# Sample attention in pairs on alternating column groups, and an earlier first row tile

## The diff under test

Samples are taken two at a time. The products of a pair are issued alternately, on two groups of 32 columns, in one step. A half of the samples takes 28 units in place of 36, a pair's steps start six units after those of the pair before, and the first row step of the schedule is 16 units earlier (`FIRST_ROW` 48 for 64), which puts the first projection step at unit 64. The loads of the last two samples' values are queued ahead of those of the output weights, and the refill of the gain rows for the sample tile (`grow`) moves from step (8, 4) to (9, 0).

```diff
@@ -342,18 +342,18 @@
 
         def sample(u):
             out = []
-            if u in (36, 72):
-                out.append(("so", u // 36 - 1))
-            hf, n = divmod(u, 36)
+            if u in (28, 56):
+                out.append(("so", u // 28 - 1))
+            hf, n = divmod(u, 28)
             if hf < 2:
-                if 3 <= n < 15:
-                    out.append(("sS", 4 * hf + (n - 3) // 3, (n - 3) % 3))
-                if n == 16:
+                for f, first in (("sS", 3), ("sV", 18)):
+                    for p in range(2):
+                        if 0 <= n - first - 6 * p < 3:
+                            out.append((f, 2 * hf + p, n - first - 6 * p))
+                if n == 13:
                     out += [("sB", hf), ("sE", hf)]
-                if 19 <= n < 22:
-                    out.append(("sT", hf, n - 19))
-                if 22 <= n < 34:
-                    out.append(("sV", 4 * hf + (n - 22) // 3, (n - 22) % 3))
+                if 15 <= n < 18:
+                    out.append(("sT", hf, n - 15))
             return out
 
         def tiles(i, j):
@@ -367,7 +367,7 @@
                    [("t", i - 1, 0)],
                    [("t", i - 1, 1)]][j]
             out = [("p", i, j // 4, j % 4)] + out
-            if (i, j) in ((-1, 4), (8, 4)):
+            if (i, j) in ((-1, 4), (9, 0)):
                 out.append(("grow", int(i > 0)))
             out = [s for s in out if s[0] == "grow" or 0 <= s[1] < NT]
             if (i, j) in ((-1, 4), (10, 2)):
@@ -385,7 +385,7 @@
             for j, names in ((0, RSTEPS[4:6]), (2, RSTEPS[6:])):
                 ROUTE.setdefault((i + (b < 3), j if b < 3 else 7), []).extend((f, b) for f in names)
         ROUTE.setdefault((NT + 1, 2), []).extend([("w1",)] + [(f, 4) for f in RSTEPS] + [("ut",)])
-        FIRST_ROW = 64
+        FIRST_ROW = 48
         for u in range(FIRST_ROW + 8 * (NT + 4)):
             i, j = divmod(u - FIRST_ROW, 8)
             SCHEDULE += unit(u) + sample(u) + (tiles(i - 2, j) if i >= 0 else [])
@@ -843,12 +843,12 @@
                 pool.dma_start(rw, A["rw"]).then_inc(S("ld_wo"), 16)
                 pool.dma_start(rb[0:1], A["rb"]).then_inc(S("ld_wo"), 16)
                 pool.dma_start(nrow, A["nffn"].broadcast_to([P, D])).then_inc(S("ld_rows"), 16)
+                values(6)
+                values(7)
                 pool.wait_ge(S("smp_exp"), 2)
                 pool.dma_start(wo, A["w_out"]).then_inc(S("ld_wo"), 16)
                 for q, c in enumerate((2, 4, 3)):
                     pool.dma_start(grow[:, q], mod_d[0:1, c * D:(c + 1) * D].broadcast_to([P, D])).then_inc(S("ld_rows"), 16)
-                values(6)
-                values(7)
 
             def rinit(step):
                 pool.wait_ge(S("att_pT"), NU)
@@ -2251,25 +2251,31 @@
                              start=(c == 0), stop=(c == len(vt) - 1))
                 ins.then_inc(S("att_pv"), 1)
 
-            def smp_scores(step, b, c):
-                hf, b4 = divmod(b, 4)
-                rr = slice(32 * b4, 32 * b4 + 32)
+            def smp_scores(step, pair, c):
+
+
+                hf, p = divmod(pair, 2)
+                two = [(b, slice(32 * (b % 4), 32 * (b % 4) + 32)) for b in (2 * pair, 2 * pair + 1)]
                 if c == 0:
-                    pe.wait_ge(S(f"ld_kc{b % 2}"), 16 * (b // 2 + 1))
+                    for b, rr in two:
+                        pe.wait_ge(S(f"ld_kc{b % 2}"), 16 * (b // 2 + 1))
                     pe.wait_ge(S("qb_ready"), 1)
-                if hf and b4 == 0:
+                if hf and p == 0:
                     pe.wait_ge(S("smp_pt"), 3)
                     if c == 2:
                         pe.wait_ge(S("smp_o"), 1)
                 c0, w = ((0, 512), (512, 512), (1024, 256))[c]
                 for hp in range(2):
-                    mm(bank[5 + c][rr, 0:w], qb[:, b, hp, :], kc[:, b % 2, hp, c0:c0 + w], start=(hp == 0), stop=(hp == 1),
-                       tile_position=(0, 32 * b4))
+                    for b, rr in two:
+                        mm(bank[5 + c][rr, 0:w], qb[:, b, hp, :], kc[:, b % 2, hp, c0:c0 + w], start=(hp == 0), stop=(hp == 1),
+                           tile_position=(0, rr.start))
                 if c == 2:
                     for hp in range(2):
-                        ins = mm(bank[7][rr, 256:264], qb[:, b, hp, :], qkT[:, 2 + hp, TP + 8 * b:TP + 8 * b + 8],
-                                 start=(hp == 0), stop=(hp == 1), tile_position=(0, 32 * b4))
-                    ins.then_inc(S("smp_s"), 1)
+                        for b, rr in two:
+                            ins = mm(bank[7][rr, 256:264], qb[:, b, hp, :], qkT[:, 2 + hp, TP + 8 * b:TP + 8 * b + 8],
+                                     start=(hp == 0), stop=(hp == 1), tile_position=(0, rr.start))
+                            if hp:
+                                ins.then_inc(S("smp_s"), 1)
 
             def smp_turn(step, hf, q):
                 pe.wait_ge(S("smp_exp"), hf + 1)
@@ -2279,18 +2285,20 @@
                     ins = pe.transpose(bank[7][0:8, 2 * P:3 * P], spp[:, 1280:1288], ident)
                 ins.then_inc(S("smp_pT"), 1)
 
-            def smp_pv(step, b, part):
-                hf, b4 = divmod(b, 4)
-                rr = slice(32 * b4, 32 * b4 + 32)
+            def smp_pv(step, pair, part):
+                hf = pair // 2
+                two = [(b, slice(32 * (b % 4), 32 * (b % 4) + 32)) for b in (2 * pair, 2 * pair + 1)]
                 if part == 0:
                     pe.wait_ge(S("smp_pt"), 3 * hf + 3)
-                    pe.wait_ge(S(f"ld_vc{b % 2}"), 32 * (b // 2 + 1))
+                    for b, rr in two:
+                        pe.wait_ge(S(f"ld_vc{b % 2}"), 32 * (b // 2 + 1))
                 for c in range(*VPART[part]):
-                    if c < 10:
-                        mm(bank[7][rr, 0:256], spt[:, c, rr], vc[:, b % 2, c, :], start=(c == 0), stop=False, tile_position=(0, 32 * b4))
-                    else:
-                        mm(bank[7][rr, 0:256], spt[0:8, 10, rr], vn[0:8, b % 2], start=False, stop=True,
-                           tile_position=(0, 32 * b4)).then_inc(S("smp_pv"), 1)
+                    for b, rr in two:
+                        if c < 10:
+                            mm(bank[7][rr, 0:256], spt[:, c, rr], vc[:, b % 2, c, :], start=(c == 0), stop=False, tile_position=(0, rr.start))
+                        else:
+                            mm(bank[7][rr, 0:256], spt[0:8, 10, rr], vn[0:8, b % 2], start=False, stop=True,
+                               tile_position=(0, rr.start)).then_inc(S("smp_pv"), 1)
 
             def mrg_turn(step, i):
                 r = rows(i)
```

## The computation

```python
# for each sample b: 8 queries, 4 heads of 64; keys and values = 1280 cached rows + 8 new rows
s = q[b] @ concat(cache_k[b], k_new[b]).T + bias     # 4 heads x 8 queries = 32 rows of scores
p = softmax(s)
o[b] = p @ concat(cache_v[b], v_new[b])
# then for every token: merge with the other mixers, output projection, norm, router, experts
x = x + g1 * (rms_groups(mix) @ w_out)
x = x + g2 * moe(rms(x) * (1 + sc2) + sh2)
```

## Where the time went without the edit

| what | value |
| --- | --- |
| time, median of 3 runs | 2570.75 us (2566.36 to 2571.59) |
| the profiled execution | 2563.86 us, span 2562.1 us |
| mean granted TensorE clock | 0.939 |
| TensorE busy | 2291.0 us, 89% of the span |
| VectorE, ScalarE, GpSimd busy | 895.5, 595.1, 287.0 us |
| load of one sample's keys | 1280 KB, 5.7 / 6.0 / 8.3 us to landing (min / median / max), issued from 826.3 to 952.4 us |
| idle time of GpSimd before these loads, for the scores of the sample that held the buffer | 66.6 us, 6 times |
| first and last product of the output projection | 1065.8 and 1475.9 us |
| last score product of the prompt attention | 1260.2 us |
| expert stage | from about 1550 us on |

### One profiled run, no edit

How to read it: one execution, slowest core, us unless ns; L and a number is a source line. 1 busy time by engine, 2 the same in 40 slices (tenths; PEclk the granted TensorE clock), 3 DMA queues, 4 the chain that set the end, 5 groups by cost and what they waited for, 6 DMA issues and landing times. The chain is left out here.

```text
span 2562.1 us, 27941 instructions
## 1 busy us (share of the span) xinstructions
PE 2291.0 (89%) x7615; PEld 1133.8 (44%) x7616; DVE 895.5 (35%) x2161; ACT 595.1 (23%) x1054; POOL 287.0 (11%) x460
## 2 busy tenths in 40 slices
PE   4698999999796898899999939999999999999993
PEld 1243555444453444455545414444444444444441
DVE  4546553026552333455466541211111111111211
ACT  3500011235541222334333211111111111111111
POOL 0001020100001000000002121111111111111111
PEclk8899999999897888799999959999999999999997
DMA  9224131422446344122246244675558788687962
GB/s 378 87 109 123 51 66 50 158 98 94 136 162 219 147 146 147 41 79 77 76 134 228 97 165 141 211 264 180 170 191 323 268 324 324 219 323 267 314 209 59
DMA packets 106526, 438.92 MB, mean 171 GB/s; under 512 B 14956, under 2 KB 53580, under 8 KB 85884
## 3 DMA queue, kind: packets, MB, share of 16 engines
q1 hardware_dynamic: 76160, 309.46, 32.4%
q0 software_dynamic: 26160, 113.16, 16.2%
q10 hardware_dynamic: 4112, 15.14, 1.5%
HBM read 356.39 MB, written 83.10 MB: 172 GB/s over the span
## 5 line engine op out<-in xcount | busy, mean ns | idle before, releaser
L2403 PE MATMUL bank<-arena 128*128 128x512 f32 x1120 | 492.4, 596 | 14.5 <-issue 14.5
L2098 PE MATMUL bank<-arena 128*128 128x512 f32 (+1 forms) x960 | 359.4, 534 | 19.5 <-ACTq L1003 19.5
L2403 PEld LDWEIGHTS bank<-arena 128*128 128x128 f32 x1120 | 212.4, 190 | 290.5 <-issue 290.5
L2319 PE MATMUL bank<-arena 128*128 128x512 f32 (+1 forms) x544 | 262.9, 619 | 0.2 <-DMA arena<-mix_d 0.2
L2098 PEld LDWEIGHTS bank<-arena 128*128 128x128 f32 x960 | 168.6, 192 | 206.4 <-issue 185.2
L2431 PE MATMUL bank<-arena 128*128 128x512 f32 x560 | 250.3, 600 | 10.0 <-issue 10.0
L1988 DVE COPY arena<-bank 128x512 f32<-128x512 f32 x50 | 34.6, 693 | 550.0 <-PE bank L2418 550.0
L2431 PEld LDWEIGHTS bank<-arena 128*128 128x128 f32 x560 | 103.7, 190 | 133.8 <-issue 130.7
L2319 PEld LDWEIGHTS bank<-arena 128*128 128x128 f32 (+1 forms) x544 | 97.1, 193 | 92.1 <-issue 91.1
L2250 PE MATMUL bank<-arena 128*128 128x64 f32 x568 | 95.9, 302 | 35.2 <-ACTq L1160 21.9
L1998 DVE TENSOR_TENSOR arena<-bank,arena 128x512 f32<-128x512 f32 (+1 forms) x50 | 34.5, 690 | 255.8 <-PE bank L2431 209.3
(11 more groups left out here) (461 smaller groups left out, 2697.4 us busy)
## 6 DMA issues: line engine op xcount, KB each, us to landing
arena<-wg SPq DMA_DIRECT2D x32, 2048.0 KB
arena<-wu SPq DMA_DIRECT2D x32, 2048.0 KB, 15.1
arena<-wd SPq DMA_DIRECT2D x32, 2048.0 KB, 8.2
arena<-mod_w SPq DMA_DIRECT2D x12, 2048.0 KB, 13.0
z_d<-arena ACTq DMA_DIRECT2D x12, 1056.0 KB, 6.4
arena<-z_d POOLq DMA_DIRECT2D x10, 1056.0 KB, 7.5
arena<-kc POOLq DMA_DIRECT2D x8, 1280.0 KB, 6.0
arena<-vc POOLq DMA_DIRECT2D x8, 1280.0 KB, 5.6
```

Of the source, the lines that this page charges most:

```text
L2098: ins = mm(bank[n % 2][:, 0:w], wz[:, i % 3, k, :], hT[:, k, t0:t0 + w], start=(k == 0), stop=(k == KT - 1))
L2319: ins = mm(bank[5 + q][0:r], l, wo[:, k, 512 * q:512 * q + 512], start=(k == 0), stop=(k == KT - 1))
L2403: ins = mm(bank[bk][:, :], xgT[:, s, k, :], m[w][:, k, :], start=(k == 0), stop=(k == KT - 1))
```

## On the chip

The kernel needs nearly the same time, 0.44% less.

| | before | after |
| --- | --- | --- |
| median of 15 runs | 2567.21 us (2559.89 to 2571.86) | 2555.26 us (2549.10 to 2562.18) |
| ratio | | 0.9956, 95% interval [0.9945, 0.9968] |
| profiled execution | 2563.86 us | 2561.29 us |

The change saves 11.3 us (0.44% of 2567). The measured 2555 us lies inside the predicted range of 2520 to 2566 us, but the saving is less than half of the 28 us that was forecast. The profiled execution of after is slower than its median (2561.3 for 2555.3 us), and that of before faster than its own.

A forecast was written before the change was run, and what follows sets the result against it. TensorE was taken to set the pace except in bare attention units. Sample steps -20, earlier row tiles -18 and refills +10 gave -28 us: 2543 us, range 2520 to 2566.

The forecast's parts named there:

- TensorE's work falls by 38 us: Sample cache products: pairing on different column groups removes 42 of 83.6 us, less each batch's tail, 38 us of TensorE work.
- Of it 20 us are time: Attention units with sample steps: of the 38 us of TensorE work removed, 20 us were counted as time saved.
- Refills give back 10 us: Sample loads: four refills and the first pair wait some 2 us each, since a pair empties both buffers; 10 us lost.
- Overlap with row tiles is worth 18 us: Sixteen more attention units beside row tiles: about 1.1 us saved for each, 18 us.
- 220 us over 11 tiles: Row tiles alone: 220 us, taken as 220/88 or 2.5 us for an eighth of a tile.
- slower case of 2578 us: Loads take 12 us or more, output weights miss the first row tile, lower clock leaves freed TensorE time unused; slower 0.08.
- the 2.7 us of a bare unit: Bare attention units before row tiles: a floor of 2.7 us each, about 16 us for six, at clock 0.50.

## Review

### Why the prediction was wrong

The direction was right and the size was not: forecast 28 us, measured 11.3 us. The main cause is that the freed TensorE time in the sample steps was counted as 20 us of time, while it was worth some 7 to 11 us. The prediction had 20 us for that less 10 us for the loads, a gain of 10 us without the earlier row tiles; the kernel with the row tiles left where they were measured no gain at all (ratio 1.0005).

- **TensorE's work falls by 38 us: nearly right.** The two groups of cache products went from 83.6 to 50.6 us, 33 us, and with the small products of the new rows it is 36 us. Eight products of a pair took 1.93 us and four products of one sample 1.92 us before. The Trainium skill, TensorEngine Tiling (Array Packing), section Key Properties, has it that different tiles can load and multiply in parallel; the trace agrees, with 1.93 us for eight products on two column groups and 1.92 us for four on one.
- **Of it 20 us are time: the step that failed.** The 20 us rested on no row. A schedule step with a sample in it takes as much TensorE time as before, since it now serves two; what is saved is 24 of 54 such steps, and each becomes a bare attention unit, one with no sample step in it. With pairs and short halves but the row tiles left at unit 80, the 80 units took 248.9 us against 246.4, TensorE was busy 16 us less, and the kernel took the same time as before (ratio 1.0005 [0.9991, 1.0018]). The last 16 units, all bare, took 45.1 us, 2.8 us each, with TensorE idle for 9.7 us at a granted clock of 0.50. A unit with a sample step in the kernel before took about 3.2 us (246.4 less 26 bare units at 2.8, over 54). So 24 steps were worth 0.4 us each, an estimate of about 10 us, and that net result of nothing is these 10 us less what the loads took. A second way gives about the same: with most of the refills cut in both kernels the change gained 19.2 us (0.9925 against 1.0000); less the 12.6 us of the earlier row tiles that leaves 6.6 us, or 10.5 with the 3.9 us that TensorE waited longer for the first keys there (8.4 for 4.5 us). By the intervals this second figure is good to some 8 us only. In the steps that remain the work is time: with the two samples' products issued one after the other, 14.8 us more of TensorE work cost 11.3 us (7 to 15 by the intervals).
- **Refills give back 10 us: right in size, and in more places than named.** The prediction counted waits of TensorE for the loads. With the loads of samples 2 to 7 cut to a small part, the changed kernel took 8.0 us less (0.9925 against 0.9956, two intervals that just meet) and the kernel before took the same (1.0000). TensorE waited 4.7 us for values, and VectorE 13.8 us, three times, for stores of attention output of 132 KB; the longest, 6.2 us, was for a store issued just after two loads of 1.28 MB. Without the refills both waits are gone. The first pair's wait, for loads that were never cut, grew from 4.2 us to between 8.0 and 14.3 us in seven executions. With those loads issued first the wait went but only 2 us were gained, less than the measurement resolves, as VectorE then waited 22.2 us for stores.
- **Overlap with row tiles is worth 18 us: too much by a third.** Row tiles from unit 64 on in place of 80, all else equal, gained 12.6 us (0.9956 against 1.0005; 8 to 17 us by the two intervals). Sixteen units with tiles took 59.7 us and the tail fell by 34.1 us; apart they take 45.1 and 34.1, so 19.5 us are won there. Part is given back: units 56 to 64 now hold the first tile's opening steps (26.2 us against 21.3), and units 80 to 126 took 198 to 202 us in the six kernels with the earlier tiles against 194 to 199 in the four without. The tail's tile also costs 17 us, not the 20 that 220 us over 11 tiles gave.
- **The lower clock: part of the loss, and of open size.** The prediction had it in its slower case of 2578 us only, and took the 2.7 us of a bare unit from a stretch at a clock of 0.50. The granted clock of units 0 to 64 fell from 0.82 to 0.69, which means more time at 1.2 GHz, after bare units in which TensorE waits for ScalarE. Two bare units took 4.28 us at a clock of 1.00 (changed kernel) and 5.26 us at 0.50 (row tiles at unit 80), and with one product added in each, 4.53 and 5.72 us in one execution. By this difference of 0.5 us a unit the 24 new bare units would be worth an estimated 12 us more at the full clock. Adding products to raise the clock did not bring this in. Three in each bare unit raised the clock to 0.84 and left the kernel's time where it was (0.9951): twelve pairs of units without a sample step took 8 us more, and the other twenty some 10 us less, the first pair's wait apart. One in each left the time too (0.9952), and with row tiles at unit 80 it changed sixteen bare units from 45.1 to 44.1 us, at a clock of 0.69 for 0.50. Two executions of kernels with one added product and the same instructions in units 28 to 56 took 84.0 us there at a clock of 0.84 and 90.3 us at 0.74. The Trainium skill, TensorE: Matmul & The Clock Gate, section Part 1: The HAM clock gate, describes a gate that follows how busy the engine has been; the trace agrees in direction (0.69 to 0.84 with the added work). No run raised the clock without added work, so how much of the 10 us that are missing from the 20 it holds stays open.

The sum as the runs have it: about 10 us from the sample steps, with what the lower clock costs them already in it, 12.6 us from the earlier tiles, and about 12 us back through the loads, 8 by the refills and some 4 at the first pair; that is 10 to 11 us, and 11.3 was measured. Each of the three terms is known to several microseconds only, so that they meet so closely is in part luck.

### What to carry to other kernels

When a steady pipeline of units carries side work as a filler, halving the filler saves the difference between a filled and a bare unit and not the engine's busy time: read both from the trace, the bare unit at the clock that it will be granted, and then move other work into the bare units, which is what paid here (12.6 us). When two buffers are consumed together, count the refill as a burst, and look at what small transfers on a loop's path are under way beside it.

### What the runs showed of the hardware

- Products on different column groups overlapped although they were not alternated: with two products of one sample and then two of the other, 8 records of 512 columns took 1.92 us, as they did alternated (1.91 us). With four and four (16 records of 256 columns) they overlapped in part, 2.82 us against 1.93 us alternated.
- A 132 KB store whose median time to landing is 1.7 us kept VectorE waiting 6 to 8 us when two 1.28 MB loads were issued from another engine's queue within about 1 us of it (store at 895.17 us, loads at 893.91 and 894.95, end of the wait at 903.88 in the changed kernel; store at 836.33, loads from 837.17 on, end of the wait at 847.88 with the first keys issued early). The Trainium skill, DMA: Bandwidth & Descriptors, section Queues, rings and completion order, describes engines that take turns between queue rows packet by packet; the traces agree that a small transfer is not kept clear of large ones on another queue (longest wait 7.91 us), and no run here separates the sharing of the engines from other causes.
- The same instructions of two bare attention units took 4.53 us at a granted clock of 1.00 and 5.72 us at 0.50 in one execution, though TensorE was busy 2.94 of the 4.53 us only.
- 45 us of added TensorE work in 32 bare units left the kernel's time where it was, but not for being free: at the full clock two bare units took 5.26 us with it and 4.28 us without, and the clock of the whole stretch rose from 0.69 to 0.84.
